# Low parts of weights and hidden values taken by VectorE instead of GpSimd in a three-layer transformer kernel

## The edit

The low parts of weight tiles (`split`) and of hidden values (`low`) go into VectorE's program, and GpSimd has no program any more. VectorE's calls of `split` are put between its other work, in the order of ScalarE's, and in each layer ScalarE's own `split` calls around the convolution are moved. In the loop of the choice, VectorE's `ahead` counts the same steps as the `ahead` of the other engines.

```diff
@@ def vector_program(e, q):
+            tile = [0]
+
+            def split(n=1):
+
+                for _ in range(n):
+                    i = tile[0]
+                    tile[0] += 1
+                    if i >= NW:
+                        return
+                    nk, width = plan[i][2:]
+                    hi, lo = (x[:, 0:nk * width] for x in wspl[i % 2])
+                    q.wait_ge(w_hi, i)
+                    e.tensor_tensor(lo, wraw[i % 2][:, 0:nk * width], hi.bitcast(F32),
+                                    ALU.subtract).then_inc(*w_lo.mark(i))
+
+            def low(dst, full, hi, key):
+                q.wait_ge(f_hi, key)
+                e.tensor_tensor(dst, full, hi.bitcast(F32), ALU.subtract).then_inc(*f_lo.mark(key))
...
             def finish(rows, scaled=False):
                 if not scaled:
                     scale(rows, 3)
+                    split()
                 gained(rows, 2)
...
+            def ahead():
+                for step in range(8 * (ETG // 4) * (ngroups // 2)):
+                    if step % 4 == 3:
+                        split()
+                    yield
+            work = ahead()
             choice = choose(0)
-            while next(choice, "exp") != "exp":
-                pass
+            for i, step in enumerate(choice):
+                if i % 7 == 6 and i < 7 * AHEAD_FIRST:
+                    next(work)
+                if step == "exp":
+                    break
+            for _ in range(AHEAD_FIRST - (i + 1) // 7):
+                next(work)
...
                         for _ in range(CHOICE_STEPS):
                             next(choice, None)
+                        next(work, None)
+            for _ in work:
+                pass
...
                     for r in range(NSEL // 8):
+                        if r in {1: (8,), 2: (0, 11), 3: (4,)}[qt]:
+                            split()
                         a_, b_ = (s_, wk) if r % 2 == 0 else (wk, s_)
...
-        def gpsimd_program(e, q):
-            tile = [0]
-
-            def split(n=1):
...
-                    q.wait_ge(w_in[i % 2], i)
-                    q.wait_ge(w_hi, i)
-                    e.tensor_tensor(lo, wraw[i % 2][:, 0:nk * n], hi.bitcast(F32),
-                                    ALU.subtract).then_inc(*w_lo.mark(i))
```

More of the change, by code:

```diff
@@ L754, in ready @@
                 def ready(i, t):
-                    q.wait_ge(f_lo, ("peer", g, 7))
+                    q.wait_ge(f_lo, ("peer", g, 7 if g % 2 else 6))
                 for c in range(2):
@@ L1345, in scalar_program @@
                     e.activation(st_b[:, 0:NT * nh], st_a[:, 0:NT * nh], ACT.Sqrt).then_inc(*rooted.mark((n, k)))
+                    if k == "ik":
+                        split()
                 for c in range(2):
-                    split()
+                    if c:
+                        split()
                     for g in range(4):
                         ch = 4 * c + g
+                        if ch == 3:
+                            split()
                         key = ((n, "conv", c), g)
@@ L1611, in attend @@
                         yield i - 4
+            split(2)
             for t in range(NT):
                 advance(r_mix1, t)
-            finish(r_mix1)
+            scale(r_mix1, 3)
+            finish(r_mix1, scaled=True)
+            split()
             def project(j, t):
@@ L1708, in vector_program @@
             for t in range(NT):
+                if t == 3:
+                    split()
                 advance(r_half[1], t)
-            finish(r_half[1])
+            scale(r_half[1], 3)
+            finish(r_half[1], scaled=True)
+            split()
             for t in range(NT):
                 add_h(("out0", t), t, 0)
+            split()
             for t in range(NT):
@@ L1795, in choose @@
                                 ALU.mult).then_inc(*gates_new.mark(t))
-            choice = choose(0)
-            while next(choice, "exp") != "exp":
-                pass
+            def ahead():
+                for step in range(8 * (ETG // 4) * (ngroups // 2)):
+                    if step % 4 == 3:
+                        split()
+                    yield
+            work = ahead()
+            choice = choose(0)
+            for i, step in enumerate(choice):
[5 more added lines that the diff above has]
+                next(work)
             for t in range(NT):
@@ L1825, in vector_program, with low_of @@
                             next(choice, None)
+                        next(work, None)
+            for _ in work:
+                pass
             def up(g):
+                hi, lo = FP[g % 2]
+                def low_of(u, j):
+                    c = 4 * u + j
+                    if g % 2:
+                        low(lo[:, c, :], act_b[(g // 2 * 8 + c) % 3], hi[:, c, :], ("peer", g, c))
+                    else:
+                        low(lo[:, c:c + 2, :], ain_b[j // 2], hi[:, c:c + 2, :], ("peer", g, c))
                 for u in range(ETG // 4):
+                    if g % 2:
+                        split()
                     for j in range(4):
@@ L1840, in up @@
                         e.tensor_tensor(x, x, gin_b[u][:, :, j, :], ALU.mult).then_inc(*gated.mark(key))
+                        if g % 2 and j:
+                            low_of(u, j - 1)
+                        elif g % 2 == 0 and j == 3:
+                            low_of(u, 0)
+                    low_of(u, 3 if g % 2 else 2)
+                    if g % 2:
+                        split()
             up(0)
@@ L1849, in vector_program, with ple @@
                             advance(r_ple, t)
-            def ple(name, rows, ar, nxt):
+                    if g < ngroups - 1 or c == 0:
+                        split()
+            def ple(name, rows, ar, F, nxt):
                 finish(rows)
+                low(F[0][1][:, 0:2, :], ar(7168, 1024).rearrange("p (k t) -> p k t", k=2), F[0][0][:, 0:2, :], name)
                 for c in range(2):
+                    split(1 + (c == 0))
                     for t in range(NT):
@@ L1874, in last_norm @@
                 advance(r_mix[0], t)
-            ple("ple", r_ple, arP, lambda t: last_norm(t - 1) if t >= 1 else None)
+            ple("ple", r_ple, arP, FP, lambda t: last_norm(t - 1) if t >= 1 else None)
             last_norm(NT - 1)
@@ L2134, in up_ff @@
                 def up_ff(f):
+                    hi, lo = L.F[f % 2]
                     for i in range(8):
+                        if i % 4 == 0:
+                            split()
                         x = L.relu_b[i % 4]
@@ L2138, in up_ff @@
                         e.tensor_tensor(x, x, x, ALU.mult).then_inc(*relu.mark((n, f, i)))
+                        for k in ([i - 1] if i % 4 else []) + ([i] if i % 4 == 3 else []):
+                            low(lo[:, k, :], L.relu_b[k % 4], hi[:, k, :], (n, f, k))
+                        if i % 4 == 3:
+                            split()
                 up_ff(0)
@@ L2148, in vector_program @@
                                 advance(L.r_ple, t)
-                ple(f"ple{l}", L.r_ple, arF[l], (lambda t: advance(r_mix[1], t)) if l == 0 else (lambda t: None))
-        def gpsimd_program(e, q):
-            tile = [0]
-            def split(n=1):
[L2156 to L2162, removed]
-                    q.wait_ge(w_in[i % 2], i)
-                    q.wait_ge(w_hi, i)
-                    e.tensor_tensor(lo, wraw[i % 2][:, 0:nk * n], hi.bitcast(F32),
-                                    ALU.subtract).then_inc(*w_lo.mark(i))
[L2168 to L2215, removed]
-                ple(f"ple{l}", arF[l], L.F)
@@ L2218, in sync_program @@
+                        if f < last or c == 0:
+                            split()
+                ple(f"ple{l}", L.r_ple, arF[l], L.F, (lambda t: advance(r_mix[1], t)) if l == 0 else (lambda t: None))
         def sync_program(e, q):
@@ L2293, in up @@
                         if before_[0] >= 0:
-                            q.wait_ge(f_lo, ("peer", before_[0], 4 * before_[1] + j + 1))
+                            q.wait_ge(f_lo, ("peer", before_[0], 4 * before_[1] + j))
                         e.dma_start(ain_b[j // 2], a_scratch[at:at + 2].rearrange("e p t -> p e t")
@@ L2331, in sync_program @@
             q.wait_ge(out_st, 0)
-        programs = (tensor_program, scalar_program, vector_program, gpsimd_program, sync_program)
+        programs = (tensor_program, scalar_program, vector_program, sync_program)
         for program in programs:
@@ L2351, in _ @@
             vector_program(e, Waits(e, False))
-        @block.gpsimd
-        def _(e):
-            gpsimd_program(e, Waits(e, False))
         @block.sync
```

## The program it belongs to

```python
u = rms_norm_2(h, g_mlp) @ w_ff1
h = h + jnp.square(jax.nn.relu(u)) @ w_ff2
...
gate = jax.nn.sigmoid(rms_norm_2(h, g_ple) @ w_ple_gate + b_ple_gate)
return h + gate * (p_i @ w_ple)
```

## Baseline

| | before |
|---|---|
| median of 3 runs | 4332.7 us (4325.4 to 4340.48) |
| the profiled execution | 4316.39 us, span 4314.6 us |
| TensorE matmuls busy | 3753.9 us (87%) |
| VectorE busy | 1903.0 us (44%) |
| ScalarE busy | 1328.0 us (31%) |
| GpSimd busy | 1440.4 us (33%) |
| chain that ended last | PE 60%, DVE 19%, ACT 8%, POOL 5%, DMA 4%, issue 3% |

### One profiled run, no edit

How to read it: one execution, slowest core, us unless ns; L and a number is a source line. 1 busy time by engine, 2 the same in 40 slices (tenths; PEclk the granted TensorE clock), 3 DMA queues, 4 the chain that set the end, 5 groups by cost and what they waited for, 6 DMA issues and landing times.

```text
span 4314.6 us, 42076 instructions
## 1 busy us (share of the span) xinstructions
PE 3753.9 (87%) x16496; PEld 2989.5 (69%) x16496; DVE 1903.0 (44%) x4020; ACT 1328.0 (31%) x1780; POOL 1440.4 (33%) x435
## 2 busy tenths in 40 slices
PE   6898888797799999999986769779998878879998
PEld 5676777686677777778775656568875755558886
DVE  3354588896322313232224773342224674342223
ACT  3354234344322222222223232132223232123222
POOL 3201322222455555464532310035542220025452
PEclk9899999998999999999998875889999875689999
DMA  3100233443444434444321210012221210012221
GB/s 110 45 30 31 76 135 132 146 154 129 166 146 137 137 122 142 139 131 139 118 93 43 77 46 1 1 59 97 88 98 48 78 39 10 0 40 97 98 95 57
DMA packets 230361, 381.09 MB, mean 88 GB/s; under 512 B 11154, under 2 KB 79122, under 8 KB 228116
## 3 DMA queue, kind: packets, MB, share of 16 engines
q1 hardware_dynamic: 230164, 378.40, 26.6%
HBM read 325.94 MB, written 52.43 MB: 88 GB/s over the span
## 4 chain that ended last, share of the span: by engine, by line
PE 60%; DVE 19%; ACT 8%; POOL 5%; DMA 4%; issue 3%; SPq 0%; DVEq 0%; ACTq 0%; POOLq 0%
PE bank L515 16%; PE bank L516 15%; PE bank L517 15%; POOL w_lo L2165 4%; PE bank L589 3%; DMA w_raw<-peer_uT_dram 3%; PE bank L613 2%; ACT w_hi L969 2%; PE bank L602 2%; DVE tmp L1840 2%; DVE area_ff L2138 2%; DVE x_lo L1482 1%; DVE area_choice L1818 1%; DVE stat L2028 1%; POOL f_lo_peer L2170 1%
## 5 line engine op out<-in xcount | busy, mean ns | idle before, releaser
L2165 POOL TENSOR_TENSOR w_lo<-w_raw,w_hi 128x2048 fp32r<-128x2048 f32 (+4 forms) x268 | 1188.5, 4436 | 2553.4 <-ACT w_hi L969 2553.4
L969 ACT ACTIVATE w_hi<-w_raw 128x2048 fp32r<-128x2048 f32 (+4 forms) x268 | 492.2, 1837 | 1486.1 <-PE bank L517 1221.1
L515 PE MATMUL bank<-x_lo,w_hi 128*128 128x512 f32 x1728 | 693.8, 401 | 100.8 <-POOL w_lo L2165 56.7
L516 PE MATMUL bank<-x_hi,w_hi 128*128 128x512 f32 x1728 | 680.8, 394 | 0.0
L517 PE MATMUL bank<-x_hi,w_lo 128*128 128x512 f32 x1728 | 679.9, 393 | 0.0
L1548 DVE TENSOR_TENSOR h<-bank,h 128x512 f32<-128x512 f32 x216 | 148.0, 690 | 888.3 <-PE bank L517 888.3
L515 PEld LDWEIGHTS bank<-x_lo,w_hi 128*128 128x128 f32 x1728 | 329.4, 191 | 179.4 <-issue 92.4
L515 PE MATMUL bank<-w_lo,f_hi_peer 128*128 128x512 f32 x1040 | 417.5, 401 | 37.8 <-POOL w_lo L2165 36.8
L516 PE MATMUL bank<-w_hi,f_hi_peer 128*128 128x512 f32 x1040 | 415.7, 400 | 0.0
L517 PE MATMUL bank<-w_hi,f_lo_peer 128*128 128x512 f32 x1040 | 415.1, 399 | 0.0
L515 PE MATMUL bank<-w_lo,x_hi 128*128 128x512 f32 (+2 forms) x816 | 332.6, 408 | 65.0 <-DVE x_lo L1482 57.6
(11 more groups left out here) (262 smaller groups left out, 5410.5 us busy)
## 6 DMA issues: line engine op xcount, KB each, us to landing
w_raw<-peer_uT_dram SPq DMA_DIRECT2D x64, 1024.0 KB, 6.1
w_raw<-peer_v_dram SPq DMA_DIRECT2D x64, 1024.0 KB, 5.1
w_raw<-w_ff_dram SPq DMA_DIRECT2D x64, 1024.0 KB, 5.2
g_scratch<-area_choice SPq DMA_DIRECT2D x16, 2048.0 KB, 7.3
area_peer<-g_scratch SPq DMA_DIRECT2D x32, 1024.0 KB, 9.0
w_raw<-w_in_dram SPq DMA_DIRECT2D x28, 1024.0 KB, 5.1
a_scratch<-tmp SPq DMA_DIRECT2D x64, 256.0 KB, 2.0
tmp<-a_scratch SPq DMA_DIRECT2D x32, 512.0 KB, 5.5
```

Source lines behind the costliest of these rows:

```text
L515: e.matmul(out, stay[0], move[1], start=first, stop=False)
L516: e.matmul(out, stay[0], move[0], start=False, stop=False)
L969: e.activation(wspl[i % 2][0][:, 0:nk * n], wraw[i % 2][:, 0:nk * n], ACT.Copy).then_inc(*w_hi.mark(i))
L2165: e.tensor_tensor(lo, wraw[i % 2][:, 0:nk * n], hi.bitcast(F32), ALU.subtract).then_inc(*w_lo.mark(i))
```

## Measured

The kernel now needs 7.3% more time.

| | before | after |
|---|---|---|
| median | 4329.98 us (4325.4 to 4340.48, 4 runs) | 4647.84 us (4639.5 to 4649.94, 4 runs) |
| ratio | 1 | 1.0727, 95% interval 1.0702 to 1.0751 |
| span of the profiled execution | 4314.6 us | 4647.4 us |

A forecast was written before the change was run, and what follows sets the result against it. TensorE idling behind VectorE's low parts in the loop of the choice was to bound the change: 27 x 11 = about 300 us lost, less 25 us gained elsewhere, +275 us, so 4610 us, range 4450 to 4740 us.

The forecast's parts named there:

- The size of a stop: Loop of the choice, every fourth step: TensorE idles at least 6.0 us, about 14 us with late loads; 11 us taken.
- the 300 us forecast: Loop of the choice: TensorE idle 11 us at each of 27 tiles, about 300 us; least 162 us, most 378 us.
- the gain elsewhere: Outside the choice of experts: 40 us gained less 15 us of new cost, a gain of 25 us.
- 40 us of gain: Outside the choice of experts: TensorE's waits for GpSimd's low parts and VectorE's slowdown beside GpSimd go, 40 us.
- 15 us of new cost: Serial key selection and norms: low parts now lie in them on VectorE, costing 15 us.
- The other side of the bet: Loop: TensorE's queue and existing waits already hide the 27 stops; about 4280 us; faster by over 0.3% given 0.10.

## Review

### Why the prediction was right

**The main cause.** The forecast was 4610 us (4450 to 4740), 275 us slower; the kernel took 4647.84 us, 317.9 us slower. The cause is the one forecast: in the loop of the choice, VectorE stands before a tile's low part until TensorE has finished the tile two before it, the load has landed and ScalarE has taken the high part; the next one-hot pair stands behind, and TensorE can't go on without it. The loop grew from 527.6 to 882.9 us, +355.3 us of a net +332.8 us in the two profiled executions. With those 27 low parts alone back on GpSimd the kernel took 4293.67 us; with a bare wait of VectorE put at the same places of the kernel before, and no work moved, it took 4735.54 us (one run).

**It is place, not work.** With the same low parts on VectorE three steps later in its order, the kernel took 4352.99 us; with the loads one tile earlier as well, 4224.49 us, 2.6% faster than before the change, with GpSimd idle. In that last kernel TensorE waited 24.1 us for one-hot pairs in the loop, against 18.6 us before the change: that is all the price of VectorE's extra work that shows. The Trainium skill, "GPSIMD Engine Reference", section "Engine selection", puts GpSimd at about twice VectorE's time for elementwise operations with two inputs; the trace agrees (4.60 us before, 2.29 us after for a tile of the same size), and that says nothing of where in VectorE's order the operation has to stand.

**The size of a stop.** The forecast gave 6.0 us as the least (high part, low part, one-hot pair) and about 14 us with the late loads, and took 11 us for each of 27. With the loads one tile earlier a stop read 6.53 us, which is the least plus the hand-overs. After the change 24 of the stops show in the timeline as TensorE's waits of 12.75 to 15.49 us for the pair, 336.4 us together and 14.0 us in the mean: taking 11 us was too cautious, since the loads are late in every stop, by turns one right behind a 2 MB store (a wait of 10.88 us) and one without it (6.28 us). The other three fall where TensorE waits for the next tokens' gates, and there it waited as long before (45.1 us in all, 45.2 us after). So ScalarE's wait for the late loads was not wholly hidden before the change, as the forecast had it: these 45.1 us stood behind it. Net, idle time in the loop grew by 312.6 us against the 300 us forecast: 336.4 us in the 24 stops and 17.4 us in 20 short waits for pairs, less 41.2 us of other waits that were there before and went. That the two are so near is luck in part: the stops were taken too short, and the idle time that went was not taken off.

**What the sum left out.** TensorE's clock. In the loop the granted clock fell from 0.94 to 0.78, and the same products took 42.7 us more busy time. After a stop of 15.30 us the eight one-hot products took 2.05 us, and the next eight 1.06 us: twice the time, as at 1.2 GHz instead of 2.4 GHz. With the stops gone (the kernel of 4224.49 us), the clock in the loop was 0.96. The clock is most of what the forecast missed: the profiled executions differ by 332.8 us instead of 275 us, 12.6 us of it idle time, 42.7 us this, and 2.5 us the gain elsewhere.

**The gain elsewhere.** The forecast put 40 us of gain and 15 us of new cost outside the loop. The net, -22.5 us, is close to the 25 us forecast, but both sides were larger: the expert stage gained 58.4 us, and the other stages lost 35.9 us (9.7 + 12.7 + 19.5 - 6.0). In the expert stage TensorE had waited 41.5 us in 15 waits for GpSimd's low parts and after the change for none of them; its idle time fell from 53.3 to 11.4 us, and its busy time by 16.5 us. The wait before the change:

```profile
PE bank L515 <- POOL w_lo L2165: 41.5, 15, 5.6
```

Of the 35.9 us, what part is the key selection, the norms or the first steps of the choice was not tried.

**The other side of the bet.** The strongest way to a faster kernel, about 4280 us, needed the 27 stops to be hidden by TensorE's queue or by waits that were there already. Three were hidden so, by the waits for the next tokens' gates. The other 24 were not, since VectorE makes the next one-hot pair only after the low part. With GpSimd taking those 27 tiles the kernel took 4293.67 us, 38.2 us less than the kernel before in the same series (4331.89 us); the forecast's sum had a gain of 25 us for everything outside the loop.

### What to carry to other kernels

An operation that moves to another engine takes its waits with it, and on an engine that works in order, all that stands behind it waits too. Before moving work to an engine with free time, ask what its next instruction feeds, and put the moved operation where its inputs have long been there; a load that was late at little cost becomes part of the path. Here the move lost 7.3% in one place and 0.5% three steps later, and with the loads one tile earlier as well the kernel was 2.6% faster than before. The earlier loads have a share in these 2.6% of their own: TensorE's waits for the next tokens' gates fell from 45.1 to 14.0 us in the loop. What they would give the kernel before was not tried.

### What was not expected of the hardware

A wait alone cost more than the wait with the work: with a bare wait of VectorE at the 27 places, and GpSimd taking the low parts, the kernel took 4735.54 us and its loop 937.7 us; with VectorE taking them 4647.84 and 882.9 us. The main reason is in one row: released together with GpSimd's 4.59 us subtraction, VectorE's four 128x128 operations took 5.29 us instead of 1.1 us. In that loop the longest of them alone took 4.52 us (4520 ns; least, median and longest are given):

```profile
L1818 DVE TENSOR_SCALAR area_choice<-con,area_choice x340: 318/336/4520, 577.0 to 1511.1; 128x128 f32<-128x128 f32 x170
```

So one of them waits for nearly all of GpSimd's instruction. The gating product of the expert stage (128x512, two inputs in the core's memory) is longer beside GpSimd too: 1597 ns in the mean before the change, and in the kernel after, where GpSimd does nothing,

```profile
L1909 DVE TENSOR_TENSOR tmp<-tmp,area_peer 128x512 f32<-128x512 f32 x107 | 70.3, 688 | 86.5 <-DMA tmp<-a_scratch 44.5 <-ACT tmp L1242 42.0
```

688 ns, as long as an addition of this size that reads from a PSUM bank (687 ns). The Trainium skill, "SBUF — State Buffer", section "Who interferes with whom", says that VectorE and GpSimd share one pair of ports as an exclusive lock, which a VectorE instruction needs for a second input in that memory or in a two-port mode. The 4.52 us beside 4.59 us agree with a lock; the mean of 1597 ns says only that the product is slower. This is why VectorE could take the low parts and still be busy for 425 us in the loop instead of 456 us, with 27 instructions more; with those 27 low parts back on GpSimd, and nothing else there, it was busy for 460 us again.
